# Half-tile loads at the two ends of a routed mixture's weight stream

## The edit

Three things. After the 4th of 8 chunks of the first step's ups, and after half of its downs, TensorE now reports it (`four_read` 2 and 3), and the queue loads the next tile of each of these slots (1 and 4, 2 and 5) as two halves of 1 MB, the first halves at the new reports; step 1 waits for those first halves ahead of its downs (`moe_first`). The up tiles of steps 5 and 6 (slots 6 and 7) are loaded as halves in the order 6a, 7a, 6b, 7b. The up phase of those steps waits for the first halves at its start and for the second halves at its 5th chunk.

```diff
-    moe_half = [{s: sem(f"moe{l}_half{s}") for s in (0, 3, 4, 5)} for l in range(2)]
+    moe_half = [{s: sem(f"moe{l}_half{s}") for s in (0, 3, 4, 5, 6, 7)} for l in range(2)]
+    moe_first = [sem(f"moe{l}_first") for l in range(2)]
...
             a = ranked(3)
-            sp.wait_ge(moe[l]["four_gates"], 1)
+            sp.wait_ge(moe[l]["four_read"], 1)
             half(0, of_expert(a, 0), 0, moe_half[l][0])
             half(3, of_expert(a, 1), 0, moe_half[l][3])
             read_by(1, 0)
...
             load_pieces(l, A["w_expert"][l, 10, :, :], PIECES[2:3])
             half(3, of_expert(a, 1), 1, moe_w[l][3])
+            sp.wait_ge(moe[l]["four_read"], 2)
+            half(1, A["w_expert"][l, 8, :, :], 0, moe_first[l])
+            half(4, A["w_expert"][l, 11, :, :], 0, moe_first[l])
             read_by(1, 1)
-            load_tile(1, 8)
-            load_tile(4, 11)
+            half(1, A["w_expert"][l, 8, :, :], 1, moe_w[l][1])
+            half(4, A["w_expert"][l, 11, :, :], 1, moe_w[l][4])
+            b = ranked(0)
+            sp.wait_ge(moe[l]["four_read"], 3)
+            half(2, of_expert(a, 2), 0, moe_first[l])
+            half(5, of_expert(b, 0), 0, moe_first[l])
             read_by(1, 2)
-            load_ranked(2, a, 2)
-            b = ranked(0)
-            load_ranked(5, b, 0)
+            half(2, of_expert(a, 2), 1, moe_w[l][2])
+            half(5, of_expert(b, 0), 1, moe_w[l][5])
             read_by(2, 0)
...
             load_ranked(3, d, 0)
-            load_ranked(6, c, 1)
-            load_ranked(7, d, 1)
+            half(6, of_expert(c, 1), 0, moe_w[l][6])
+            half(7, of_expert(d, 1), 0, moe_w[l][7])
+            half(6, of_expert(c, 1), 1, moe_half[l][6])
+            half(7, of_expert(d, 1), 1, moe_half[l][7])
             read_by(5, 1)
...
                 for w in range(3):
                     sp.wait_ge(moe[l]["pe"], p * 6 + pe_read[w])
-                    if w < 2:
-                        for x in range(2):
-                            load_ranked(((0, 3), (6, 7))[w][x], e[x], w)
+                    if w == 0:
+                        for x, s in enumerate((0, 3)):
+                            load_ranked(s, e[x], 0)
                     else:
                         for y, done in enumerate((moe_w[l], moe_half[l])):
-                            for x, s in enumerate((4, 5)):
-                                half(s, of_expert(e[x], 2), y, done[s])
+                            for x, s in enumerate(((6, 7), (4, 5))[w - 1]):
+                                half(s, of_expert(e[x], w), y, done[s])
...
                     for k in range(KC):
                         if g == 0 and k == 4:
                             pe.wait_ge(M["xe_dve"], p + 1)
+                        if g == 1 and k == 4 and halves is not None:
+                            for s, _ in tiles:
+                                pe.wait_ge(moe_half[l][s], halves * 16)
                         mm = spread_over(ranges, w, 8, g, xe, k, slice(0, 512), k == 0, k == KC - 1)
-                        if first and g == 0 and k == 3:
-                            mm.then_inc(M["four_gates"], 1)
+                        if first and k == 3:
+                            mm.then_inc(M["four_read"], 1)
...
+                if split:
+                    pe.wait_ge(moe_first[l], 64)
...
                     mm = spread_over(ranges, w, 4, 2 + half, hmid, f, slice(512 * half, 512 * half + 512), f == 0, f == 3)
+                    if first and x == 3:
+                        mm.then_inc(M["four_read"], 1)
```

More of the change, by code:

```diff
@@ L928, in program @@
                 ("pe", "onehot", "xe_act", "xe_dve", "oht", "silu", "hidden", "turned", "y_high", "y_low",
-                 "chain", "half", "four_gates", "kept"))
+                 "chain", "half", "four_read", "kept"))
            for l in range(2)]
     moe_w = [[sem(f"moe{l}_w{s}") for s in range(SLOTS + 4)] for l in range(2)]
-    moe_half = [{s: sem(f"moe{l}_half{s}") for s in (0, 3, 4, 5)} for l in range(2)]
+    moe_half = [{s: sem(f"moe{l}_half{s}") for s in (0, 3, 4, 5, 6, 7)} for l in range(2)]
+    moe_first = [sem(f"moe{l}_first") for l in range(2)]
     out_ready, out_saved = sem("out_ready"), sem("out_saved")
@@ L1909, in late_routing, with step @@
                 mm.then_inc(psum_full, 1)
-            def step(p, ranges, gates, ups, downs, first=False, split=False, downs_split=None, last=False):
+            def step(p, ranges, gates, ups, downs, first=False, split=False, halves=None, last=False):
                 pe.wait_ge(M["xe_act"], p + 1)
@@ L1946, in step @@
                 w = [s for s, _ in downs]
-                if downs_split is not None and not last:
+                if split:
+                    pe.wait_ge(moe_first[l], 64)
+                if halves is not None and not last:
                     for s, _ in downs:
-                        pe.wait_ge(moe_half[l][s], downs_split * 16)
+                        pe.wait_ge(moe_half[l][s], halves * 16)
                 for x in range(8):
@@ L1969, in experts @@
             with pe.Fori(STEPS - 2, extra + (STEPS - 1)) as p:
-                step(p, HALVES, ((0, p), (3, p)), ((6, p - 1), (7, p - 1)), ((4, p), (5, p)), downs_split=p - 4)
+                step(p, HALVES, ((0, p), (3, p)), ((6, p - 1), (7, p - 1)), ((4, p), (5, p)), halves=p - 4)
             p, loads = extra + (STEPS - 1), extra + (STEPS - 2)
-            step(p, WIDE, ((0, p), (3, p)), ((6, loads), (7, loads)), ((4, p), (5, p)), downs_split=extra + (STEPS - 5),
+            step(p, WIDE, ((0, p), (3, p)), ((6, loads), (7, loads)), ((4, p), (5, p)), halves=extra + (STEPS - 5),
                  last=True)
```

## What the kernel has to compute

```python
def hier_moe(x, w_rg, b_rg, w_re, b_re, w_gate, w_up, w_down):
    ...
    t = x.reshape(-1, D)
    ...
    combine = (group_w[:, :, None] * within[:, None, :]).astype(x.dtype)
    y = jnp.zeros_like(t)
    for g in range(G):
        hg = jax.nn.silu(jnp.einsum('td,edf->tef', t, w_gate[g])) * jnp.einsum('td,edf->tef', t, w_up[g])
        y = y + jnp.einsum('tef,efd->td', hg * combine[:, g, :, None], w_down[g])
    return y.reshape(B, S, D)
```

## Where the time went without the edit

| | |
|---|---|
| time, median of 3 runs | 1449.41 us (1448.98 to 1449.96) |
| the profiled execution: time, span | 1453.34 us, 1451.5 us |
| TensorE (PE) busy | 1374.4 us, 95% |
| VectorE, ScalarE, GpSimd busy | 806.7, 570.3, 174.3 us |
| main DMA queue | 349.34 MB, 59.8% of 16 engines' span |
| chain that ended last: PE, DMA, VectorE, ScalarE | 76%, 12%, 7%, 3% |
| expert matmuls (line 1889) in that chain | 14% |
| waits for expert tiles in that chain (arena, ring) | 8%, 3% |

### Its profile

How to read it: one execution, slowest core, us unless ns; L and a number is a source line. 1 busy time by engine, 2 the same in 40 slices (tenths; PEclk the granted TensorE clock), 3 DMA queues, 4 the chain that set the end, 5 groups by cost and what they waited for, 6 DMA issues and landing times.

```text
span 1451.5 us, 25027 instructions
## 1 busy us (share of the span) xinstructions
PE 1374.4 (95%) x9936; PEld 1071.4 (74%) x9936; DVE 806.7 (56%) x1442; ACT 570.3 (39%) x1006; POOL 174.3 (12%) x168
## 2 busy tenths in 40 slices
PE   7999999999999999999999999997989999997896
PEld 6776899999868999999889994443538777453343
DVE  6867777676776766667764855111119466221112
ACT  4566544444565544446434632111116353111111
POOL 2000164232100531313000010000000001000000
PEclk9999999999999999999999999998999999999998
DMA  9141274444314445443541769999997158999993
GB/s 394 54 175 59 82 300 169 183 170 177 117 59 156 175 181 209 190 175 124 226 172 68 300 246 371 393 430 427 426 425 284 60 245 326 396 419 426 426 425 154
DMA packets 30791, 355.41 MB, mean 245 GB/s; under 512 B 3670, under 2 KB 5078, under 8 KB 7904
## 3 DMA queue, kind: packets, MB, share of 16 engines
q1 hardware_dynamic: 29328, 349.34, 59.8%
q0 software_dynamic: 928, 4.30, 0.8%
q10 hardware_dynamic: 432, 0.32, 0.1%
HBM read 352.86 MB, written 1.09 MB: 244 GB/s over the span
## 4 chain that ended last, share of the span: by engine, by line
PE 76%; DMA 12%; DVE 7%; ACT 3%; issue 1%; POOL 1%; SPq 0%; DVEq 0%; ACTq 0%; POOLq 0%
PE psum L1889 14%; PE psum L1327 14%; PE psum L1329 13%; PE psum L1328 13%; DMA arena<-w_expert_dram 8%; DMA ring<-w_expert_dram 3%; PE psum L1874 2%; PE psum L1392 2%; PE psum L1360 2%; DVE weight_low L2603 1%; PE psum L1729 1%; PE psum L1728 1%; PE psum L1730 1%; PE psum L1857 1%; PE psum L1655 1%
## 5 line engine op out<-in xcount | busy, mean ns | idle before, releaser
L1327 PE MATMUL psum<-x_high,weight_low 128*128 128x256 f32 (+1 forms) x1096 | 319.2, 291 | 8.0 <-DVE x_low L2743 2.4
L2603 DVE TENSOR_TENSOR weight_low<-ring,weight_high 128x1024 fp32r<-128x1024 f32 x196 | 251.1, 1292 | 114.3 <-ACT weight_high L2127 113.6
L1328 PE MATMUL psum<-x_low,weight_high 128*128 128x256 f32 (+1 forms) x1096 | 312.5, 285 | 0.0
L1329 PE MATMUL psum<-x_high,weight_high 128*128 128x256 f32 (+1 forms) x1096 | 311.9, 285 | 0.0
L2127 ACT ACTIVATE weight_high<-ring 128x1024 fp32r<-128x1024 f32 x196 | 204.8, 1055 | 146.0 <-PE psum L1329 110.1
L1327 PEld LDWEIGHTS psum<-x_high,weight_low 128*128 128x128 f32 x1096 | 207.1, 189 | 20.4 <-issue 8.4
L1328 PEld LDWEIGHTS psum<-x_low,weight_high 128*128 128x128 f32 x1096 | 207.5, 189 | 0.8 <-issue 0.5
L1329 PEld LDWEIGHTS psum<-x_high,weight_high 128*128 128x128 f32 x1096 | 208.0, 190 | 0.0
L1889 PE MATMUL psum<-ring,xn 128*32 128x512 f32 (+2 forms) x800 | 147.5, 629 | 12.3 <-DMA ring<-w_expert_dram 12.3
L1327 PE MATMUL psum<-hidden_high,weight_low 128*128 128x272 f32 (+1 forms) x512 | 145.9, 285 | 0.1
L1329 PE MATMUL psum<-hidden_high,weight_high 128*128 128x272 f32 (+1 forms) x512 | 145.9, 285 | 0.0
(11 more groups left out here) (412 smaller groups left out, 2488.8 us busy)
## 6 DMA issues: line engine op xcount, KB each, us to landing
ring<-w_dense_dram SPq DMA_DIRECT2D x68, 2048.0 KB, 7.9
ring<-w_expert_dram SPq DMA_DIRECT2D x52, 2048.0 KB, 18.8
ring<-w_expert_dram SPq DMA_DIRECT2D x24, 1024.0 KB, 14.9
ahead_a<-w_expert_dram SPq DMA_DIRECT2D x10, 2048.0 KB, 17.9
arena<-w_expert_dram SPq DMA_DIRECT2D x10, 2048.0 KB, 19.9
constants_sb<-w_expert_dram SPq DMA_DIRECT2D x5, 2048.0 KB, 19.6
in_tokens<-w_expert_dram SPq DMA_DIRECT2D x6, 1280.0 KB, 22.0
arena<-scratch_dram POOLq DMA_DIRECT2D x1, 3328.0 KB, 18.5
```

What stands on the lines that cost most here:

```text
L1327: pe.matmul(o, wl[:, c % 4, cols], high, start=start, stop=False)
L1328: pe.matmul(o, wh[:, c % 4, cols], low, start=False, stop=False)
L1329: return pe.matmul(o, wh[:, c % 4, cols], high, start=False, stop=stop)
L2603: v.tensor_tensor(split_view(wl, (name, j), c), quarter_view((name, j), q), split_view(wh, (name, j), c).bitcast(F32), ALU.subtract).then_ ...
```

## Measured

The kernel now needs 0.5% less time.

| | before | after |
|---|---|---|
| time, median (lowest to highest) | 1449.96 us (1448.98 to 1451.82), 5 runs | 1443.24 us (1441.93 to 1443.97), 5 runs |
| the profiled execution: time, span | 1453.34, 1451.5 us | 1443.97, 1442.2 us |
| ratio of the times | | 0.995, 95% interval 0.9935 to 0.9964 |

The kernel is 6.7 us faster; the interval allows 5.2 to 9.4 us. The two profiled spans lie 9.3 us apart, because the profiled execution of before was 3.4 us above the median of before, and that of after 0.7 us above its own.

A forecast was written before the change was run, and what follows sets the result against it. The prediction took the mixtures, from the second step on, to be bound by the expert-tile stream at 425 GB/s; 1.9 + 3.3 + 1.5 + 3 = 9.7 us gave 1439.7 us, stated as 1440.0 us, range 1436.5 to 1443.5 us.

The forecast's parts named there:

- hole: last gates sooner, first mixture: Stream hole at 904 to 912 us, near the end of the first step's downs: closing it gains 1.9 us.
- ups' wait, first mixture: TensorE's idle time from 1060 us to 1071.08 us, around the last gates and ups: about 3.3 us gained.
- hole: last gates sooner, second mixture: Same hole at 1256 to 1260 us: 1.3 us, perhaps 0.4 more beside it; 1.5 us in the sum.
- ups' wait, second mixture: TensorE idles 2.3 us in the second mixture's like stretch; the forecast took 3 us.
- The stream bounds the mixtures, and a hole in it costs its missing bytes.: Second step to last: DMA full at 425 GB/s; first mixture's hole lacks 1.9 us of bytes, and filling it advances the stream.
- The ups can start when the gates end.: Last ups: first halves land about 4.9 us sooner, but the gates before hold TensorE, so about 3.3 us is gained.
- All of it lies on the path, as what follows each mixture waits for it.: Behind each mixture: the whole 9.7 us sum shortens the kernel, since what follows waits for the mixture.
- the way to the other side: Expert stream: 16 more half-size transfers cost 0.8 us each, 13 us, giving about 1453 us; chance of slower 0.02.
- Step 5's earlier ups gain nothing by themselves.: Ups of step 5, loaded in halves: starting them earlier brings no gain of its own.

## Afterwards

### Why the prediction was right in the main, and its sum too large

The forecast was 1440.0 us, a gain of 9.7 us by the sum of its terms, with a range of 1436.5 to 1443.5 us. Measured were 1443.24 us and 6.7 us (5.2 to 9.4 us by the interval). That is 0.3 us inside the range, and so partly luck.

A mixture works in steps of three matmul phases on TensorE: gates, ups and downs. **The main cause of the gain** is that the last up phase of each mixture no longer waits for whole tiles, and, second, that the stream of expert tiles has no hole near the end of the first step (360 and 287 GB/s over 8 us before, 426 and 424 GB/s after). With the up tiles of the last two steps loaded in halves and nothing else, the kernel was 5.2 us faster (3.2 to 7.3 us), and the last ups, which had waited 2.73 and 2.30 us, followed the gates at once. With only the first step giving its slots back in halves, it was 4.1 us faster (1.9 to 6.4 us), and the hole was gone. The two do not simply add up: 9.3 us together, against 6.7 us for the whole change and 7.8 us when it was measured again, though the intervals leave room for it.

| term | forecast, us | in the traces, us |
|---|---|---|
| hole: last gates sooner, first mixture | 1.9 | 2.2 |
| ups' wait, first mixture | 3.3 | 2.7 |
| hole: last gates sooner, second mixture | 1.5 | 1.65 |
| ups' wait, second mixture | 3.0 | 2.3 |
| late constants table | none | -1.2 to -1.4 |
| sum | 9.7 | 7.5 to 7.7 |

The sum was too large chiefly by two things: the waits ahead of the ups, 6.3 us forecast and 5.0 us found, and the late table, for which no term stood.

The holes' terms are the advance of the last gates: in the first mixture they began 181.58 us after the first gates (1061.28 - 879.70) and after the change 179.37 us (1059.30 - 879.93); in the second 290.36 us (1408.59 - 1118.23) and then 288.71 us (1403.40 - 1114.69) after the first block of the dense stage between the mixtures. They are not the hole's alone, as the first and the last of these points show:

- *The stream bounds the mixtures, and a hole in it costs its missing bytes.* It held in the first mixture: the forecast took 1.9 us of shortfall against 425 GB/s, and with the hole filled and nothing else the last gates moved by 2.4 us. For the second mixture it is not shown: with the hole filled and nothing else, the last gates began 0.7 us later than before, behind an up phase of the step before that took 8.74 us, and the last up tiles landed only 0.8 us sooner.
- *The ups can start when the gates end.* The mechanism held; the size was off. The 3.3 us in the first mixture were all the idle time between 1060 and 1071.08 us. Of that, 0.58 us lay ahead of the gates, waiting for the gates' own tiles, and only 2.73 us ahead of the ups. Halving the ups removes the second alone. In the second mixture it was 2.30 us, not 3. When the change was measured again, a wait of 0.9 us for the second halves was left there.
- *All of it lies on the path, as what follows each mixture waits for it.* This step failed. Behind the first mixture TensorE moved ahead by 4.9 us (2.2 + 2.7), but the queue by 2.2 us only. A constants table that the next dense stage needs is the fifth load behind the mixture in that queue. Before, it had 2 us to spare; now TensorE waited 1.1 us for it. With the table moved ahead of three of the dense tiles in the queue, the wait vanished, the stretch behind the mixture was 1.4 us shorter, and the kernel took 1438.87 us.
- *Transfers of half the size could cost the full stream 0.8 us each (the way to the other side).* The 0.8 us stood on no row, and no run shows it: 425 GB/s from 940 to 1060 us before and after. The Trainium skill ("DMA: Bandwidth & Descriptors", section Bandwidth) gives a transfer of 1 MB issued from GpSimd an efficiency of 78%, and one of 16 MB 97%. This trace doesn't show that loss; here SyncE issues the halves, one behind another in a full queue.
- *Step 5's earlier ups gain nothing by themselves.* Not settled, and doubtful. With the ups of steps 5 and 6 in halves and the hole left as it was, the last gates, which are step 6's, began 1.0 us sooner in the first mixture (180.62 us after the first gates) and 0.8 us sooner in the second (289.56 us). Three traces with both parts of the change agree within 0.3 us in either distance, but the kernel before was traced once. On top of the filled hole no gain shows in the first mixture: 2.4 us with the hole's part alone, 2.2 us with both. No run halved step 6 alone.

The terms of the traces add up to a little more than the 6.7 us that were timed, within the interval. The spans of the two profiled executions differ by still more, 9.3 us: the profiled execution of before has its last ups in the second mixture at 8.77 us (1417.96 to 1426.73) where the one after has about 7 us. These 1.7 us come from TensorE's clock, which fell behind the wait ahead of that phase (0.81 on average from 1418 to 1427 us).

The forecast had no term for the clock, and some of the timed gain goes with it. Among 25 runs of the kernel before, 0.001 more of mean granted clock goes with about 1.2 us less time (clocks from 0.982 to 0.989, times from 1446.58 to 1455.94 us); the mean over eight runs of the whole change was 0.9886, that over the 25 was 0.9862. At like clock, by an estimate that fits one common slope to all 63 runs taken together, the whole change gives 5.9 us, the halved ups alone 4.9 us and the first step alone 2.4 us. How much of the clock's share the change itself brought about is not shown. Some of it arises ahead of the mixtures, where nothing was altered: the first gates began at 879.70 us in the trace before and at 876.60 us when the change was measured again, with a mean clock of 0.97 and 1.00 over the first 200 us.

### What to carry to other kernels

Where a stage waits for a stream of tiles, look for two places: a hole in the stream (its shortfall in bytes over the full rate is a first estimate of its price: 1.9 us here, where 2.4 us were found), and the engine's idle time directly ahead of the phase that needs the last tile. Count only the idle time in front of that very phase. Then follow the same queue past the stage: if the engine gains more than the queue does, the first small load behind it can become the next wait, and its place in the queue may be free to change.

### What the runs showed of the hardware

A short wait of TensorE can cost more than its length, and not every time. Behind a wait of 2.74 us the granted clock averaged 0.66 over 5 us and the next phase took 8.77 us (with only the first step giving its slots back in halves, first mixture); behind 2.73 us in the kernel before, in the first mixture, the like phase took 7.07 us; behind 2.30 us, in the second, 8.77 us. In the slow stretch matmuls of a group started 0.85 us apart instead of 0.43 us, half speed, which is the lower of the clock's two levels (1.2 and 2.4 GHz). The Trainium skill ("TensorE: Matmul & The Clock Gate", Part 1) describes a gate with these two levels that follows how busy the array has been and whose timing differs from run to run; the traces agree in the two levels, and in that a like wait is followed by the lower one in one place and not in another. Where the change removed the wait, in two executions of the whole change and in two mixtures each, the last ups ran at full clock, though in one of the four a wait of 0.9 us for the second halves was left.
